# Where the copies and gathers of a neighbour table are issued: in the first block, or behind the experts' last staged copy

**Profile.** One profiled execution on the slowest core, in us unless ns is written; L12 is line 12 of the kernel. 1 busy time (PEld: TensorE's weight loads), 2 busy tenths in 40 slices (PEclk: granted clock), 3 DMA queues, 4 the chain that ended last, 5 costly groups with the idle time before them and its releaser, 6 DMA issues.

```text
span 2015.7 us, 28031 instructions
## 1 busy us (share of the span) xinstructions
PE 1915.7 (95%) x10572; PEld 1178.9 (58%) x10573; DVE 886.9 (44%) x1400; ACT 722.0 (36%) x1190; POOL 587.7 (29%) x624
## 2 busy tenths in 40 slices
PE   5997999989999999999999989999999999999998
PEld 3975333323333333333333279888888898898887
DVE  2646211212111212111222166658797575577983
ACT  3552111111111111111111156655665456646662
POOL 2321544433424443254534304000332030001340
PEclk8998999999999999999999989999999999999999
DMA  9999899998998999999999955445456464563553
GB/s 356 321 378 404 345 422 422 422 422 355 421 422 330 422 422 422 358 419 422 422 422 422 415 175 197 145 155 190 157 188 209 153 201 136 166 209 127 190 198 112
DMA packets 186557, 608.39 MB, mean 302 GB/s; under 512 B 10504, under 2 KB 115236, under 8 KB 133512
## 3 DMA queue, kind: packets, MB, share of 16 engines
q1 hardware_dynamic: 180976, 585.14, 75.6%
q0 software_dynamic: 5280, 22.00, 3.1%
q10 hardware_dynamic: 224, 0.19, 0.0%
HBM read 606.22 MB, written 9.26 MB: 305 GB/s over the span
## 4 chain that ended last, share of the span: by engine, by line
PE 71%; DMA 18%; DVE 5%; ACT 2%; SPq 2%; issue 1%; POOL 0%; DVEq 0%
PE bank L931 21%; PE bank L1318 15%; PE bank L969 11%; PE bank L1343 8%; DMA ring<-in_w_down 7%; PE bank L971 5%; DMA ring<-in_w_gate_up 4%; DMA side<-in_w_gate_up 3%; PE bank L1270 2%; DMA consts<-in_w_gate_up 2%; PE bank L1283 1%; DMA probs<-in_w_in 1%; PE bank L1040 1%; SPq L765 1%; DMA qkv<-in_w_gate_up 1%
## 5 line engine op out<-in xcount | busy, mean ns | idle before, releaser
L1318 PE MATMUL bank<-ring,qkv 128*64 128x512 f32 x2240 | 494.3, 595 | 24.9 <-DMA ring<-in_w_gate_up 19.4
L1318 PEld LDWEIGHTS bank<-ring,qkv 128*64 128x64 f32 x2240 | 155.3, 137 | 345.7 <-issue 294.1
L1802 DVE TENSOR_TENSOR split<-ring,split 128x2048 fp32r<-128x2048 f32 x104 | 249.4, 2398 | 115.4 <-ACT split L2243 115.2
L969 PE MATMUL bank<-hT_both,split 128*128 128x512 f32 x800 | 281.3, 396 | 0.4 <-DVE split L1802 0.4
L1343 PE MATMUL bank<-ring,qkv 128*64 128x512 f32 x1120 | 252.9, 597 | 7.0 <-DMA ring<-in_w_down 6.5
L2243 ACT ACTIVATE split<-ring 128x2048 fp32r<-128x2048 f32 x104 | 199.2, 1916 | 131.3 <-PE bank L931 126.2
L971 PE MATMUL bank<-hT_both,split 128*128 128x256 f32 x800 | 224.2, 280 | 0.0
L1790 DVE SCALAR_TENSOR_TENSOR out_halves<-bank,small,out_halves 64x512 fp32r<-64x512 f32 x70 | 52.5, 750 | 347.8 <-ACT out_halves L2226 347.3
L2215 ACT ACTIVATE qkv<-qkv 128x512 f32<-128x512 f32 x35 | 22.1, 631 | 499.7 <-DVE qkv L1776 499.7
L1776 DVE TENSOR_SCALAR qkv<-bank 128x512 f32<-128x512 f32 x35 | 24.2, 692 | 401.7 <-PE bank L1318 401.7
L2559 POOL TENSOR_TENSOR gated_hi<-probs 128x512 fp32r<-128x512 f32 x22 | 31.0, 1411 | 491.9 <-ACT probs L2388 491.9
(11 more groups left out here) (382 smaller groups left out, 3070.9 us busy)
## 6 DMA issues: line engine op xcount, KB each, us to landing
ring<-in_w_down SPq DMA_DIRECT2D x150, 1024.0 KB, 18.0
ring<-in_w_gate_up SPq DMA_DIRECT2D x70, 1024.0 KB, 19.2
probs<-in_w_gate_up SPq DMA_DIRECT2D x62, 1024.0 KB, 19.4
ring<-in_w_in SPq DMA_DIRECT2D x56, 1024.0 KB, 5.4
ring<-in_w_up SPq DMA_DIRECT2D x44, 1024.0 KB, 5.1
qkv<-in_w_gate_up SPq DMA_DIRECT2D x31, 1024.0 KB, 22.8
consts<-in_w_gate_up SPq DMA_DIRECT2D x31, 1024.0 KB, 21.8
side<-in_w_gate_up SPq DMA_DIRECT2D x31, 1024.0 KB, 24.7
```

The costliest lines, as they stand in the source:

```text
L969: pe.matmul(b[:, :].rearrange("p (h t) -> p h t", h=2), w_high[:, k, rows], hT_both[:, :, k, :], start=(k == 0), stop=False, skip_group_ch ...
L1318: last = pe.matmul(hidden[q][CAP * j:CAP * j + CAP, :], xgT[:, k % 4, k // 4, :], unit_at(k)[:, c:c + 512], start=False, stop=(k == KC - 1 ...
L1802: dve.tensor_tensor(low, unit_at(u % RING_L), high.bitcast(F32), ALU.subtract).then_inc(low_done, 1)
```

**Timings so far.**

| what | before |
|---|---|
| median of 3 runs | 2021.14 us (2019.9 to 2021.53) |
| span of the profiled execution | 2015.7 us |
| TensorE busy | 1915.7 us (95%) |
| VectorE, ScalarE, GpSimd busy | 886.9, 722.0, 587.7 us |
| moved by DMA | 608.39 MB, 302 GB/s on average |
| 32 gathers, median from issue to landing | 5.6 us |
| 2 copies, median from issue to landing | 17.2 us |

**Computes.**

```python
def neighbourhood_attention(q, k, v, rpb):
    ...
    def row_block(args):
        r, q_row = args
        ...
        dr = rs + jnp.arange(win_r) - r + (NA_ROWS - 1)
        bias = rpb[:, dr[None, :, None], dc[:, None, :]]
        s = jnp.einsum('bqhd,brqjhd->bhqrj', q_row, k_nb).astype(jnp.float32)
        s = s + bias.astype(jnp.float32)[None]
        p = jax.nn.softmax(s.reshape(B, C_HEADS, GRID_W, win_r * NA_COLS), axis=-1)
        ...

def reference(x, c, ...):
    x = first_block(x, c, ...)      # attention, then 32 experts, the 4 best of each token
    return second_block(x, ...)     # two layers with the neighbourhood attention
```

**Patch.** The two copies, the wait for them and the 32 gathers leave their place in GpSimd's program behind the first block's loads and stand behind the experts' last staged copy, after the loads of `bdown` and `bands` and ahead of the wait for the whole table. Nothing else moves.

```diff
             for to, source in loads:
                 pool.dma_start(to, source).then_inc(vectors_in, 16)
-            for layer_ in range(LAYERS):
-                pool.dma_start(rpb_copies[layer_], rpb[layer_].rearrange("h r c -> (h r c)").partition_broadcast(GRID_W))\
-                    .then_inc(rpb_out, 16)
-
-            pool.wait_ge(rpb_out, 16 * LAYERS)
-            pitch = HEADS * RPB_HEAD
-            for layer_ in range(LAYERS):
-                for r in range(GRID_H):
-                    for rk in range(GRID_H):
-                        ...
-                        pool.dma_start(to, source).then_inc(neighbours_out, 16)
+
             pool.wait_ge(h_ready, 5)
...
             pool.wait_ge(landed_moe[STAGED - 1], 16 + EXPERTS - 1)
             pool.dma_start(bdown, b_down[0]).then_inc(bdown_in, 16)
             pool.dma_start(const("bands"), shape_table[:, bands_from:bands_from + bands_n]).then_inc(bands_in, 16)
+            for layer_ in range(LAYERS):
+                pool.dma_start(rpb_copies[layer_], rpb[layer_].rearrange("h r c -> (h r c)").partition_broadcast(GRID_W))\
+                    .then_inc(rpb_out, 16)
+
+            pool.wait_ge(rpb_out, 16 * LAYERS)
+            pitch = HEADS * RPB_HEAD
+            for layer_ in range(LAYERS):
+                for r in range(GRID_H):
+                    for rk in range(GRID_H):
+                        ...
+                        pool.dma_start(to, source).then_inc(neighbours_out, 16)
             pool.wait_ge(neighbours_out, 16 * LAYERS * GRID_H * GRID_H)
             for l in range(LAYERS):
                 pool.wait_ge(layer_in, TT * l + TT)
```

More of the change, by code:

```diff
@@ L2527, in _ @@
             pool.dma_start(const("bands"), shape_table[:, bands_from:bands_from + bands_n]).then_inc(bands_in, 16)
+            for layer_ in range(LAYERS):
[6 more added lines that the diff above has]
+                    for rk in range(GRID_H):
+                        start = layer_ * GRID_W * pitch + (rk - r + NA_ROWS - 1) * RPB_ROW + NA_COLS - 1
+                        source = bass.AP(rpb_copies.tensor, start, [[pitch - 1, GRID_W], [RPB_HEAD, HEADS], [1, GRID_W]])
+                        to = neighbours[layer_, GRID_W * (r % 2):GRID_W * (r % 2) + GRID_W, r // 2, :,
+                                        GRID_W * rk:GRID_W * rk + GRID_W]
+                        pool.dma_start(to, source).then_inc(neighbours_out, 16)
             pool.wait_ge(neighbours_out, 16 * LAYERS * GRID_H * GRID_H)
```

**Effect.** The edit hardly moved the run time (+0.31%).

| | before | after |
|---|---|---|
| median of 8 runs, us | 2020.26 | 2025.99 |
| lowest and highest, us | 2016.08, 2021.92 | 2022.80, 2029.73 |
| profiled execution: span, us | 2015.7 | 2023.0 |
| TensorE busy, us | 1915.7 | 1918.7 |

The changed kernel takes 1.0031 times the time of the kernel before (95% interval 1.0021 to 1.0041): slower by 4 to 8 us. The profiled execution of after took 2024.79 us. The instructions are the same on TensorE, VectorE and ScalarE; only GpSimd's order differs.

The account below looks back on a forecast made before the run. TensorE, always busy, was taken to bound the first block, and the experts' last weights, with DMA saturated, the seam. Minus 0.5, plus 2, plus 0.5 us gave about 2023 us, range 2018 to 2030 us.

Parts of the forecast that it names:

- Nothing to gain in the first block: First block: TensorE waits for hardly any load, so removing copies and gathers gains 0 to 1 us; minus 0.5 in the sum.
- Copies beside the experts' last weights delay the chain: Seam: copies worth 4.4 us of DMA; only the part before 1158.5 us delays the chain, 1 to 3 us.
- Parameters barely in time: Layer 0: parameter loads behind the gathers arrive at 1196 to 1208 us, VectorE first uses them at 1207.41 us.
- small waits: Last term of the sum: plus 0.5 us for small waits.
- the gathers did fit beside them: Seam: the gathers' own DMA time, about 15 us, just fits beside DMA shares of 0.67 and 0.55 over 40 us.
- The strongest way to end slower: Layer 0: gathers crowd its weight stream, parameters come late; 8 to 10 us, 2030 us; slower by over 0.2% had 0.30.
- the likeliest case: Whole kernel: time within 0.2% of before, chance 0.61.

**Why the prediction was right on the path and wrong on the size.**

- **Nothing to gain in the first block** was right. The prediction said that TensorE waits for hardly any load there, and allowed 0 to 1 us. With the copies and gathers gone, the DMA share between 91 and 130 us fell from 0.97 to 0.60, while TensorE stayed busy in all of the 39 us. From a matmul of the first block's projections, just ahead of the copies' old place (66.95 us before, 68.43 after), to the first expert's matmuls (207.16, 208.50) it took 140.21 us before and 140.07 after, and from there to the end of the issue of the last expert's down weights 922.8 and 922.7 us.
- **Copies beside the experts' last weights delay the chain** (of work that ends last) was the right mechanism, but the size of this term of the sum was the step that failed. The prediction put 1 to 3 us, 2 in the sum, because it charged only the part of the copies that runs before 1158.5 us, when the last weights landed in the kernel before. That end moves out with the copies. Measured, the last weight unit took 34.0 us from issue to landing and not 28.9, the matmuls on the last down weights ended 5.1 us later (counted from the end of these loads' issue), and layer 0's first matmul of the pooling branch started 4.3 us later. The two copies, 1.9 MB issued at 1145.5 us, had landed by 1162.88 us, when GpSimd starts the gathers that wait for them, whereas the last weight unit landed at about 1164.9 us. So the whole of the copies was through ahead of the last weight unit, though SyncE had issued that unit 14 us before them. At the 403 GB/s that the DMA engines moved between 1144 and 1163 us (400 before, between 1143 and 1158.5 us) 1.9 MB are worth 4.7 us; what made the other 0.4 us is not shown.
- **The main cause of the slowdown is these copies**, shown from both sides. With the copies and gathers held back until the last weight unit had landed, and layer 0's parameters loaded ahead of the gathers, the waits for the last down weights were 0.21 and 0.64 us, nearly as in the kernel before (0.16 and 0.63), and the time 0.9994 (0.9984 to 1.0004) of it. With two copies of the same size added to the kernel before, and no gather moved, the wait was 4.10 us, layer 0's first pooling matmul came 5.5 us later and the time was 1.0020 (1.0010 to 1.0031) of before. The Trainium skill, page "DMA: Bandwidth & Descriptors", section "Issuing engines are not separate DMA queues", says that DMAs started by different engines run on the same 16 DMA engines and interleave. The trace agrees, with the copies through ahead of a unit of SyncE's queue issued 14 us earlier. The same page of the Trainium skill, section "Queues, rings and completion order", has each DMA engine take turns between the queues that have work. The trace agrees in its counts of DMA packets, taken over the 16 engines together: between 1156 and 1162 us, with both queues at work, 112 packets of the copies ended beside 114 of the down weights. A packet of the copies is 14,880 bytes and one of the down weights 8,192, so the copies moved 1.67 of 2.60 MB there.
- **Parameters barely in time**: that the parameters behind the table would be in time was right, "barely" was not. The prediction had them arrive at 1196 to 1208 us, for a first use at 1207.41 us. They landed by about 1199.9 us, since the gathers needed only one stall of 4.56 us and the parameter loads 2.9 to 3.5 us and not some 6; the first use was at 1212.93 us, directly behind the instruction ahead of it. Of the 13 us to spare 5.5 come from the delay itself, and 7.5 would have been left without it. The 0.5 us that the sum had for small waits was not spent on them, and TensorE waited for no weights in layer 0, so the gathers did fit beside them.
- **The strongest way to end slower** that the prediction named was that the gathers crowd layer 0's weights and the parameters come late, at 8 to 10 us. That was not the way taken: with the gathers held until they ran wholly beside layer 0, nothing was lost. The crowding does occur where the gathers run ahead of layer 0's first weight unit: with the gathers alone issued at 1147 us, that unit took 23.71 us to land, TensorE waited 13.7 us for the norm behind it, and the kernel took 1.0040 times the time of before.
- **The time**: 2023 us was forecast, counted from the first three runs' median of 2021.14 us, with within 0.2% as the likeliest case; measured were 2025.99 us against 2020.26, a ratio of 1.0031 (1.0021 to 1.0041). The range held it, the likeliest case did not. That the range held is in part luck: the sum with its largest value for the copies (3 us) ends at 2024 to 2025 us, and the room up to 2030 us was there for the gathers. In the two profiled executions, 7.3 us apart, the seam (the passage from the experts to layer 0) accounts for 4.3 us. Another 1.3 us stand ahead of the last expert's down weights; TensorE was already 1.5 us later at 67 us, before the moved work could act. The remaining 1.8 us appear in the two layers, from the first pooling matmul to the end (797.3 us before, 799.0 after; 797.8 to 799.0 in the three kernels of the experiments). No run shows a cause for these two, and they may be the scatter of single executions (2016.08 to 2021.92 us in the kernel before).

**What to carry to other kernels.**

Ahead of work that is moved to a quieter place, look at what its first DMA meets there: here the passage from the DMA-bound experts to layer 0 looked half idle (a DMA share of 0.67 and 0.55 between 1160 and 1200 us), but the moved copies met the tail of the experts' loads ahead of it, and a later issue on another queue went through beside these loads and not behind them. Charge such traffic in full to the loads that the chain waits for, not only the part up to the old end. Holding GpSimd's issues until the last landing took the cost away here (0.9994 of the time of before).

**What the runs showed of the hardware.**

- GpSimd's queue did not wait behind the backlog of SyncE's. The load of 1 MB that GpSimd issues just ahead of the copies, nearly 14 us after the last down weight unit, landed in 10.5 us while that unit was 34.0 us on its way; with the copies held back it took 10.3 us. The two copies took 13.6 to 16.6 us from issue to landing beside the weights, and 7.8 to 10.2 us once the down weights had landed.
- Two kinds of traffic of GpSimd's queue press on SyncE's in different places: 1.9 MB of copies delayed the landing of the last down weights by 5.1 us (4.8 us where the copies were spare ones); the gathers in pieces of 64 floats, which started in the same place, delayed it by 2.1 us, and it was layer 0's first unit behind them that came late (23.7 us to land, where the first two units took 13.7 and 16.2 us before). Packet counts fit both: with the gathers alone, between 1164 and 1175 us, the two queues ended 1045 and 1047 packets, but the gathers' data packets are of 4,096 bytes and those of layer 0's weights of 1,024, so GpSimd's queue moved 2.85 MB beside 1.06 MB of SyncE's; beside the down weights' packets of 8,192 bytes, between 1158 and 1163 us, it moved 0.68 MB beside 1.31. I had expected the gathers' cost to fall on the down weights too.
- TensorE's clock gave some back. When layer 0's first 48 matmuls began, the granted clock stood at the lower level (0.50, 1.2 GHz) in every kernel; they took 8.63 us at a mean of 0.65 before and 7.84 us at 0.73 after, and 8.55 us at 0.66 with the two spare copies. Before, the clock had fallen between 1163 and 1164 us, with TensorE busy, ahead of its wait of 5.1 us for the norm behind the last expert. After, it fell at 1161 to 1162 us, at the end of the wait of 4.37 us for the down weights, was back at 1.00 from 1165 us and fell again at 1174 to 1175 us, inside a wait of 6.4 us for the norm. Why the clock came back sooner in layer 0 then is not shown.
